# Five places instead of seven for weight blocks as they arrive from memory

**Trace summary.** How to read it: one execution, slowest core, us unless ns; L and a number is a source line. 1 busy time by engine, 2 the same in 40 slices (tenths; PEclk the granted TensorE clock), 3 DMA queues, 4 the chain that set the end, 5 groups by cost and what they waited for, 6 DMA issues and landing times.

```text
span 1251.1 us, 16319 instructions
## 1 busy us (share of the span) xinstructions
PE 1240.4 (99%) x6406; PEld 1052.2 (84%) x6406; DVE 800.3 (64%) x1207; ACT 659.3 (53%) x1000; POOL 31.0 (2%) x36
## 2 busy tenths in 40 slices
PE   9999999999999999999999999999999999999998
PEld 8888888888888888899968887888888887888886
DVE  5655556978667555578998765655556675655554
ACT  7544546668574444454525645544445655644443
POOL 0000000010000000000001000000001000000000
PEclk9999999999999999999999999999999999999999
DMA  9755555552355555554335534655554444555541
GB/s 367 271 185 184 186 186 193 162 184 85 113 182 185 186 187 190 180 169 181 112 115 200 200 118 166 206 189 189 190 190 152 175 146 137 185 189 196 186 151 34
DMA packets 62139, 218.92 MB, mean 175 GB/s; under 512 B 6640, under 2 KB 9968, under 8 KB 61552
## 3 DMA queue, kind: packets, MB, share of 16 engines
q1 hardware_dynamic: 61920, 217.63, 51.9%
q10 hardware_dynamic: 144, 0.26, 0.1%
HBM read 216.81 MB, written 1.05 MB: 174 GB/s over the span
## 4 chain that ended last, share of the span: by engine, by line
PE 91%; DVE 6%; ACT 1%; issue 0%; POOL 0%; DVEq 0%; ACTq 0%; POOLq 0%
PE bank L1966 26%; PE bank L1968 26%; PE bank L1967 25%; DVE arena L1811 3%; PE bank L2005 2%; PE bank L2213 2%; PE bank L2006 1%; DVE w_lo L1176 1%; PE bank L2360 1%; PE bank L2321 1%; PE bank L2183 1%; PE bank L2332 1%; PE bank L2625 1%; PE bank L2353 0%; ACT w_hi L633 0%
## 5 line engine op out<-in xcount | busy, mean ns | idle before, releaser
L1176 DVE TENSOR_TENSOR w_lo<-w_raw,w_hi 128x1024 fp32r<-128x1024 f32 x384 | 469.9, 1228 | 349.8 <-ACT w_hi L633 348.7
L633 ACT ACTIVATE w_hi<-w_raw 128x1024 fp32r<-128x1024 f32 x384 | 405.4, 1059 | 431.8 <-PE bank L1968 412.1
L1966 PE MATMUL bank<-w_hi,x_hl 128*128 128x512 f32 (+2 forms) x912 | 353.8, 388 | 1.9 <-DVE x_hl L1198 1.9
L1968 PE MATMUL bank<-w_hi,x_hl 128*128 128x512 f32 (+2 forms) x912 | 349.6, 383 | 0.0
L1967 PE MATMUL bank<-w_lo,x_hl 128*128 128x512 f32 (+2 forms) x912 | 349.4, 383 | 0.0
L1966 PEld LDWEIGHTS bank<-w_hi,x_hl 128*128 128x128 f32 x912 | 171.5, 188 | 34.3 <-DVE x_hl L1198 2.3
L1968 PEld LDWEIGHTS bank<-w_hi,x_hl 128*128 128x128 f32 x912 | 171.4, 188 | 33.4
L1967 PEld LDWEIGHTS bank<-w_lo,x_hl 128*128 128x128 f32 x912 | 171.6, 188 | 32.0
L1966 PE MATMUL bank<-w_hi,h_hi 128*128 128x512 f32 (+1 forms) x364 | 141.9, 390 | 0.0
L1968 PE MATMUL bank<-w_hi,h_lo 128*128 128x512 f32 (+1 forms) x364 | 141.3, 388 | 0.0
L1967 PE MATMUL bank<-w_lo,h_hi 128*128 128x512 f32 (+1 forms) x364 | 141.2, 388 | 0.0
(11 more groups left out here) (319 smaller groups left out, 1403.3 us busy)
## 6 DMA issues: line engine op xcount, KB each, us to landing
w_raw<-weights_d SPq DMA_DIRECT2D x394, 512.0 KB, 3.5
arena<-weights_d SPq DMA_DIRECT2D x4, 512.0 KB, 5.3
arena<-ln_rows_d SPq DMA_DIRECT2D x2, 1024.0 KB, 5.6
arena<-late_d SPq DMA_DIRECT2D x1, 1056.0 KB, 7.6
arena<-first_d SPq DMA_DIRECT2D x2, 512.0 KB, 5.4
xs<-x_d SPq DMA_DIRECT2D x2, 512.0 KB, 7.3
kv_mem<-mem_d SPq DMA_DIRECT2D x1, 1024.0 KB, 12.2
out_d<-xs SPq DMA_DIRECT2D x4, 256.0 KB, 2.3
```

Of the source, the lines that this page charges most:

```text
L633: nc.scalar.activation(w_hi[:, slot(b), :], w_raw[:, b % RAW, :], ACT.Copy).then_inc(hi_ready, 1)
L1176: nc.vector.tensor_tensor(w_lo[:, slot(b), :], w_raw[:, b % RAW, :], w_hi[:, slot(b), :].bitcast(F32), ALU.subtract).then_inc(lo_ready, 1)
L1966: nc.tensor.matmul(out, wh, xh, start=start, stop=False, skip_group_check=True)
L1968: return nc.tensor.matmul(out, wl, xh, start=False, stop=stop, skip_group_check=True)
```

**Starting point.**

| what | value |
|---|---|
| median of 3 runs | 1254.69 us (1252.62 to 1254.76) |
| profiled execution | 1252.91 us, span 1251.1 us |
| PE, DVE, ACT, POOL busy over the span | 1240.4, 800.3, 659.3, 31.0 us |
| bytes moved | 218.92 MB, mean 175 GB/s |
| granted TensorE clock, mean | 0.999 |
| mixer, 608 to 622 us: PE, DVE, ACT busy | 14.00, 14.00, 10.92 us of 14 |
| mixer, 622 to 637 us: PE, DVE, ACT busy | 15.00, 15.00, 4.13 us of 15 |
| mixer, 637 to 660 us: PE, DVE, ACT busy | 22.70, 21.85, 8.09 us of 23 |
| 660 to 720 us: PE, DVE, ACT busy | 57.64, 46.34, 36.56 us of 60 |

**Reference program.**

```python
def first_block(x, p, ...):
    h = x
    ...
        h = h + 0.5 * swiglu(rms_norm(h, g_ffn1[i]), w_ffn1_gate[i], w_ffn1_up[i], w_ffn1_down[i])
        u = rms_norm(h, g_mix[i]) @ w_in[i]
        ...
        h = h + jnp.concatenate([o_mla, o_diff], axis=-1) @ w_out[i]
        h = h + 0.5 * swiglu(rms_norm(h, g_ffn2[i]), w_ffn2_gate[i], w_ffn2_up[i], w_ffn2_down[i])
        gate = jax.nn.sigmoid(rms_norm(h, g_ple_in[i]) @ w_ple_gate[i] + b_ple_gate[i])
        h = h + gate * rms_norm(p[i] @ w_ple_proj[i], g_ple_out[i])

def hybrid_ab_mixer(x, w_in, lb, hg_norm_g, cv_w, cv_b, cv_ln_g, cv_ln_b, w_out):
    h = x @ w_in
    q, f_pre, i_v, g, a, a_gate = jnp.split(h, ...)
    f = lb + (1.0 - lb) * jax.nn.sigmoid(f_pre)
    k = (1.0 - lb) * jax.nn.sigmoid(-f_pre)
    o = hgrn2_chunked(heads(q), heads(k), heads(i_v), heads(jnp.log(f)))
    ...
    u = a * jax.nn.sigmoid(a_gate)
    u = lax.conv_general_dilated(u, cv_w, ..., padding=[(CV_K - 1, 0)], feature_group_count=CV_CH) + cv_b
    u = jax.nn.silu(layer_norm(u, cv_ln_g, cv_ln_b))
    return jnp.concatenate([o, u], axis=-1) @ w_out

def second_block(x, mem, ...):
    for l in range(DEPTH_2):
        if l % 2 == 0:
            y = hybrid_ab_mixer(x, ...)
        else:
            y = multiscale_pool_mixer(x, ...)
        x = layer_norm(ALPHA * x + y, ...)
        y = memory_cross_attention(x, mem_n, ...)
        x = layer_norm(ALPHA * x + y, ...)
        y = swiglu_ffn(x, ffn_wg[l], ffn_wu[l], ffn_wd[l])
        x = layer_norm(ALPHA * x + y, ...)
```

**Modification.** One constant is changed. `LATER` is worked out from it and goes from 3 to 1. The lines that read either are shown below the diff, as they stand in both kernels.

```diff
 TILES = 8
 BLK = TILES * P
-RAW = 7
+RAW = 5
 RING = 5
```

**After the run.** The edit hardly moved the run time (+0.39%).

With five places the kernel took 1258.17 us (median of 5, 1257.81 to 1259.17), against 1254.08 us before (median of 5, 1252.62 to 1254.76): a ratio of 1.0039, interval 1.0028 to 1.005, so 4.1 us by the medians. The profiled span went from 1251.1 to 1256.4 us. Of 21 executions of the kernel before, those with a mean granted clock of 0.998 took 1253.68 to 1254.58 us and those with 0.999 or more 1252.35 to 1253.38 us; the profiled one belongs to the latter, while three of the five behind the median lie at the former's times, so the 4.1 us are rather too few than too many.

The account below looks back on a forecast made before the run. TensorE was taken to bound the kernel, busy for 1240.4 of 1251.1 us. VectorE's 4.8 us loss less 0.3 us left 4.5 us: 1254.7 + 4.5 = 1259.2 us, predicted as 1259 us, range 1255.5 to 1263 us.

Parts of the forecast that it names:

- nearly all loads have lead to spare: Outside the mixer: loads start about 16 us ahead and land in 3.5 us; two places fewer take about 6 us, costing nothing.
- blocks 12 to 15 hold back the loads of 17 to 19: In the mixer: split blocks 17 to 19 arrive late, so VectorE ends the third near 624.5 instead of 619.7 us, 4.8 us lost.
- the two stalls forecast: In the mixer: VectorE, splitting three blocks in one go before, now stalls twice, able to begin them near 616.2, 619.8 and 623.3 us.
- VectorE has no slack: In the mixer: VectorE, busy without a gap from 608 to 637 us, cannot win back the 4.8 us; 4.5 us reach TensorE.
- the 0.3 us that were taken off: Before the last chain of states: VectorE idles only 0.30 us, so 0.3 us was deducted from the 4.8 us lost.
- the one on blocks 0 and 1: In the mixer's input matrix: these blocks delay two more splits, ahead of waits that mostly absorb it; no loss added.
- path to no loss: Behind the mixer stall: later-needed convolution taps and other TensorE blocks absorb it, time near 1255 us; within 0.2% given 0.26.

**Why the prediction was right, and which step of it failed.**

The main cause is that blocks of the mixer's input matrix which TensorE reads without their being split (0, 1 and 12 to 15) keep their places in `w_raw` until TensorE is done with them. With five places, the loads that wait for these places (a hold, below) are mostly of blocks that VectorE splits soon, 5, 6 and 17 to 19. VectorE has no idle time there to make up for a late block, so it ended the split of block 19 4.95 us late (624.67 instead of 619.72 us), and TensorE started the next products that need it 4.95 us late (649.22 instead of 644.27 us). With just the six loads behind these blocks (5, 6 and 17 to 20) put back to their old order of waiting and all others as late as with five places, the kernel took 1253.08 us, against 1253.03 us before.

- The forecast was 1259 us, 4.5 us more; 1258.17 us were measured, 4.1 us more by the medians and 5.3 us more by the profiled spans.
- That nearly all loads have lead to spare held: the kernel with those six loads put back has a ratio to the kernel before of 1.0001 (interval 0.9993 to 1.001).
- That blocks 12 to 15 hold back the loads of 17 to 19 was right, and the times with it: the prediction had VectorE end the split of 19 near 624.5 us, and it did at 624.67 us. (Its own terms, 3.5 us to land and 1.06 us on ScalarE behind the ends at 615.1 and 618.6 us, give 619.7 and 623.2 us for the second and third start, not 619.8 and 623.3, and so 4.7 us lost, not 4.8.) Delaying only the loads of blocks 17 to 20 in the kernel before gave 1258.33 us, against 1253.03 us. Of the two stalls forecast, about 2.4 us each by its times, that kernel shows 2.71 and 1.68 us ahead of blocks 18 and 19; with five places they are only 0.22 and 1.67 us, as VectorE comes late already.
- That VectorE has no slack held: 4.95 us at block 19 became 4.95 us at TensorE, without the 0.3 us that were taken off. With six places, VectorE's 1.38 us became 1.37 us at TensorE.
- The step that failed is the one on blocks 0 and 1, whose hold on blocks 5 and 6 was to be mostly absorbed by waits behind it. There are no such waits: before, the timeline lists no wait of VectorE between the split of block 6, at 580.87 us, and 656.99 us, and it is busy for 25.68 of the 26 us from 582 to 608 us. With five places it came 2.97 us late to block 6 and was still 2.89 us late at block 16. With this hold left and the one behind 12 to 15 taken away, the kernel took 1257.81 us, 4.8 us more than before; an absorbed hold would have cost under 1 us.
- The two holds do not add up. The one behind 12 to 15 alone costs 4.6 to 5.3 us, the one behind 0 and 1 alone 4.8 us, both together 4.1 us by the medians and 5.3 us by the spans; with neither nothing is lost. VectorE can't split block 19 before it arrives, however late VectorE comes, so the second hold swallows most of the lateness that the first leaves. Not all of it: with both, TensorE waited 0.55 us for VectorE ahead of block 4, started blocks 12 to 15 at 608.58 instead of 608.10 us, and so freed their places later. Of the 4.8 us of the first alone, about 3.2 are VectorE's lateness; the rest is TensorE's clock, which falls when it waits there: with filler products in that wait the same kernel took 1256.26 us.
- So the sum came out with one wrong term in it. The first hold was put at nothing because later waits were to absorb it; it adds little only because the second hold lies behind it, and that is luck.
- The prediction's path to no loss, taps of the convolution that are needed later than they run, was not open: the taps stand in a fixed order ahead of the masked scores and the chains of states, which TensorE waits for. VectorE wrote the first masked scores at 641.41 instead of 636.46 us, again 4.95 us late.

**What to carry to other kernels.**

The depth of a ring of buffers is set by the few blocks that are held longest, not by the mean lead of a load: here 388 of 394 loads could spare two places together at no cost, and the loss lay in the other six. Where two stalls lie on the same chain, the idle time that a trace shows behind the second is not its cost, since the first has hidden part of it; only taking each away alone tells. An engine with a fixed order and no idle time passes a late input on in full, so look for its next real gap before calling a wait absorbed.

**What the hardware showed that was not expected.**

A drop of TensorE's clock cost time beside the wait ahead of it. With seven places and all loads as late as with five but those behind blocks 12 to 15, TensorE waited 0.64 and then 1.99 us for VectorE, with a block of eight products between. The granted clock then fell to 0.92 and 0.74 in two stretches of 5 us, and the next block of eight products took 5.35 instead of 3.70 us, part of it at 1.2 instead of 2.4 GHz. With 10 filler products in those waits the clock stayed at 1.00 there and the block at 3.70 us, and the median was 1256.26 us where it had been 1257.81 us.

The same two waits don't always bring the clock down. In the profiled execution with five places TensorE waited longer there, 2.71 and 1.99 us, and did less (10.30 instead of 12.37 us busy of the 15 from 640 us on), yet the granted clock stayed at 1.00 and the blocks took 3.70 us:

```profile
640.00:655.00 15.00, 10.30 (x67) 5.43 (x66) 14.57 (x37) 0.63 (x4) 0.00 (x0) 1.00 0.21 70
```

What decides it in an execution is not shown here. The Trainium skill's page "TensorE: Matmul & The Clock Gate", section "HAM oscillation — how this bites in real kernels", describes a kernel in which a wait for a transfer between bursts of matmuls puts the engine back to its slow clock, so that the next burst starts slow. The rows of the kernel with the waits of 0.64 and 1.99 us look like that, with 0.74 and waits for VectorE; those with five places, at 1.00, do not.

Nor does a drop always cost something. With all loads late but those behind blocks 0 and 1, it fell on the block ahead of the chain products, which took 5.40 us; TensorE then waited only 0.29 us for VectorE, instead of 1.99 us with five places, and the chain products started at 648.97 us, about as with five places (649.22 us):

```profile
642.63 0.72 PE L2648 MATMUL bank<-arena 32*128 32x128 f32 x14 [2.61 <-DVE arena L1830]
643.28 5.40 PE L2632 MATMUL bank<-w_raw,xs 128*128 128x512 f32 x8
648.97 0.71 PE L2661 MATMUL bank<-arena 128*128 128x128 f32 x4 [0.29 <-DVE xs L1876]
```

With six places, three of eleven executions, at a mean clock of 0.997, took 1257.18 to 1257.73 us, and the others, at 0.999 or more, 1253.85 to 1255.06 us. In the profiled one of the three, the clock was 0.70 from 645 to 650 us, where the block of eight products took 4.88 us, and 0.77 from 675 to 680 us. So drops of the clock that only some executions have move this kernel's time by more than the 1.5 us by which its median stands above the kernel before.
